# Identity made on chip, first weights requested sooner, tile 1's normalisation moved, and the sums over partition groups moved from TensorE to VectorE

**Profiler page.** How to read it: one execution, slowest core, us unless ns; L and a number is a source line. 1 busy time by engine, 2 the same in 40 slices (tenths; PEclk the granted TensorE clock), 3 DMA queues, 4 the chain that set the end, 5 groups by cost and what they waited for, 6 DMA issues and landing times.

```text
span 941.5 us, 16121 instructions; the slowest of 8 cores (938.7 to 941.5 us)
## 1 busy us (share of the span) xinstructions
PE 922.2 (98%) x4666; PEld 436.0 (46%) x4666; DVE 589.7 (63%) x993; ACT 426.7 (45%) x1103; POOL 430.8 (46%) x375
## 2 busy tenths in 40 slices
PE   5999999999999999999999999999999999999997
PEld 3544444444444444444444444444444444444443
DVE  3485687968868786786845555464555645555435
ACT  4363545454454535545264354544545355353312
POOL 6342434554343444436536363544535535355342
PEclk9999999999999999999999999999999999999999
DMA  9998344496233352524979434233243324441152
GB/s 181 189 193 219 112 118 135 107 171 187 68 135 107 96 134 92 176 69 108 223 163 188 148 113 134 83 120 112 92 134 126 99 90 114 111 135 46 57 146 112
DMA packets 62022, 121.05 MB, mean 129 GB/s; under 512 B 6624, under 2 KB 35680, under 8 KB 61936
## 3 DMA queue, kind: packets, MB, share of 16 engines
q1 hardware_dynamic: 53024, 103.10, 36.6%
q0 software_dynamic: 8912, 16.91, 12.3%
HBM read 103.34 MB, written 33.55 MB: 145 GB/s over the span
## 4 chain that ended last, share of the span: by engine, by line
PE 94%; DMA 2%; DVE 1%; issue 1%; ACT 1%; POOL 0%; DVEq 0%; SPq 0%; POOLq 0%; ACTq 0%
PE psG L446 57%; PE psO L589 22%; PE psG L546 12%; PE psG L559 2%; DMA Win<-win 1%; PE psG L589 1%; DMA ring<-x 1%; DVE tmpw L798 0%; PE psG L523 0%; ACT xs L625 0%; DVE hT L732 0%; DVE hT L752 0%; PE psG L533 0%; PE psG L568 0%; POOL small L955 0%
## 5 line engine op out<-in xcount | busy, mean ns | idle before, releaser
L446 PE MATMUL psG<-hT,Win 128*128 128x512 bf16 (+1 forms) x2592 | 571.7, 377 | 3.7 <-DMA Win<-win 2.8
L446 PEld LDWEIGHTS psG<-hT,Win 128*128 128x128 bf16 x2592 | 251.3, 98 | 288.4 <-issue 6.9
L991 POOL TENSOR_TENSOR ring<-ring,tmpo 128x1024 f32<-128x1024 f32 x60 | 147.9, 2465 | 84.2 <-DVE tmpo L920 84.2
L700 ACT ACTIVATE tmpo<-psO 128x1024 f32<-128x1024 f32 x60 | 61.2, 1020 | 122.9 <-PE psO L589 122.8
L589 PE MATMUL psO<-Wout,yT 128*128 128x512 bf16 x512 | 115.7, 379 | 0.0
L985 POOL TENSOR_TENSOR small<-small 128x1 f32<-128x1 f32 x64 | 42.9, 670 | 157.1 <-DVE small L896 154.2
L546 PE MATMUL psG<-Wv,hT 128*128 128x512 bf16 x512 | 113.1, 379 | 0.2 <-DVE tmpa L851 0.2
L625 ACT ACTIVATE xs<-ring,small 128x256 bf16<-128x256 f32 x224 | 93.5, 497 | 26.3 <-POOL small L955 26.3
L589 PE MATMUL psO<-Win,yT 128*128 128x512 bf16 x464 | 104.9, 379 | 0.0
L673 ACT ACTIVATE vbuf<-psG,small 128x512 bf16<-128x512 f32 x64 | 46.3, 773 | 119.3 <-DVE small L836 119.3
L980 POOL TENSOR_TENSOR yT<-tmpa,tmps 128x512 bf16<-128x512 f32 x64 | 80.7, 1271 | 32.9 <-DVE tmps L842 32.5
(11 more groups left out here) (87 smaller groups left out, 778.4 us busy)
## 6 DMA issues: line engine op xcount, KB each, us to landing
ring<-x SPq DMA_DIRECT2D x72, 512.0 KB, 5.2
ring<-x SPq DMA_DIRECT2D x224, 128.0 KB, 4.1
x<-ring SPq DMA_DIRECT2D x32, 512.0 KB, 3.8
out<-ring SPq DMA_DIRECT2D x31, 512.0 KB, 2.8
Win<-win POOLq DMA_DIRECT2D x8, 512.0 KB, 13.3
Win<-winz POOLq DMA_DIRECT2D x8, 512.0 KB, 14.0
Wout<-wout POOLq DMA_DIRECT2D x4, 512.0 KB, 21.5
Wv<-winv POOLq DMA_DIRECT2D x4, 512.0 KB, 15.5
```

What stands on the lines that cost most here:

```text
L446: i = e.matmul(out=dst, lhsT=Win[:, slot, dk, :], rhs=rhs[:, dk, :], start=(dk == 0), stop=(dk == 7))
L700: e.activation(out=tmpo[nOut[s] % 2][:, :], in_=pso(k, j), func=AF.Square, scale=RD, accum_out=c_pss(k, j)).then_inc(a_po, 1)
L991: e.tensor_tensor(out=x_in[:, :], in0=x_in[:, :], in1=tmpo[n % 2][:, :], op=ALU.add).then_inc(g_add, 1)
```

**Timings so far.**

- Measured times, us: 943.84, 1021.27, 1055.78
- Profiled execution: its own time, us: 943.01
- Profiled execution: span of the slowest core, us: 941.5
- Spans of the 8 cores, us: 938.7 to 941.5
- Granted TensorE clock, core 0: 0.997
- TensorE matmul busy: 922.2 us, 98% of the span
- VectorE busy: 589.7 us, 63%
- ScalarE busy: 426.7 us, 45%
- GpSimd busy: 430.8 us, 46%

**Task.**

```python
def rmsnorm(x, g):
    y = x * lax.rsqrt(jnp.mean(x * x, axis=-1, keepdims=True) + EPS)
    return y * g

def even_layer(h, w_in, conv_w, pool_w, pool_scale, w_out):
    proj = h @ w_in                                   # 1024 -> 3072
    xa, gb, gc, za, xp, zp = jnp.split(proj, 6, axis=-1)
    ya = short_gated_conv(xa, gb, gc, conv_w) * jax.nn.silu(za)   # gb * conv3(gc * xa)
    yb = multiscale_pool(xp, pool_w, pool_scale) * jax.nn.silu(zp)
    return jnp.concatenate([ya, yb], axis=-1) @ w_out

def odd_layer(h, w_in, ln_g, ln_b, w_s, b_s, w_out):
    u, v, z = jnp.split(h @ w_in, 3, axis=-1)         # 1024 -> 3072
    v = layernorm(v, ln_g, ln_b)
    sv = tril(w_s) @ v + b_s                          # per head, chunks of 128 tokens
    return (u * sv * jax.nn.silu(z)) @ w_out

for i in range(DEPTH):                                # DEPTH = 2
    h = rmsnorm(x, pre_norm[i])
    m = even_layer(h, ...) if i % 2 == 0 else odd_layer(h, ...)
    x = x + rmsnorm(m, post_norm[i])
```

**Patch.** Four things are changed.

- The identity matrix for TensorE's transposes is no longer loaded and cast; GpSimd writes it with one `affine_select`. The constants lose 128 columns.
- In the first block the request for the first input weights no longer waits until row group 1 has landed, and the second stands behind the reciprocal root of row group 1; later weight requests are reordered, and the loads of tile 1 wait for one more weight request. TensorE does four more warming matmuls before the second half-width pair.
- Within tile 0's block the steps are reordered: squares of tile 1 stand ahead of some of tile 0's steps, folds of the pooling weights stand later, and VectorE does its part of `("B", 0, 2)` at `("late", 0, 2)`, behind the transposes of tile 1.
- The sum over the four partition groups is done on VectorE: four copies bring the groups to partitions 0 to 31, and one reduction adds them. GpSimd adds epsilon and takes the power on 32 partitions, and three copies on VectorE (`vb`) bring the result back to the other groups. The steps are placed anew in the blocks of both layers.

```diff
@@ -18,7 +18,7 @@
 NA = 112
-NA2 = 384
+NA2 = 256
 RING = 6
@@ -35,11 +35,12 @@
     st = [("ldp", 0, 0), ("ldp", 0, 1), ("ldp", 0, 2), ("ldp", 0, 3), ("ldp", -1, 0),
-          ("sq", 0, 0), ("var", 0, 0), ("w0", 0, 0), ("w0", 0, 1), ("sq", 0, 1), ("var", 0, 1), ("pre", 0, 0), ("sq", 0, 2), ("var", 0, 2),
+          ("sq", 0, 0), ("var", 0, 0), ("w0", 0, 0), ("sq", 0, 1), ("var", 0, 1), ("w0", 0, 1), ("pre", 0, 0), ("sq", 0, 2), ("var", 0, 2),
           ("pre", 0, 1), ("tr", 0, 0), ("sq", 0, 3), ("var", 0, 3), ("tr", 0, 1), ("pre", 0, 2),
-          ("pre", 0, 3), ("tr", 0, 2), ("tr", 0, 3), ("wx", 0, 0), ("plw", 0, 0), ("w0", 0, 3),
-          ("sq", -1, 0), ("var", -1, 0), ("pre", -1, 0), ("w0", 0, 4), ("w0", 0, 2), ("wx", 0, 1), ("w0", 0, 6), ("w0", 0, 7),
+          ("pre", 0, 3), ("tr", 0, 2), ("tr", 0, 3), ("w0", 0, 3), ("w0", 0, 4),
+          ("sq", -1, 0), ("var", -1, 0), ("pre", -1, 0), ("wx", 0, 0), ("plw", 0, 0), ("w0", 0, 2), ("wx", 0, 1), ("w0", 0, 6), ("w0", 0, 7),
           ("w0", 0, 5), ("wx", 0, 2), ("w0", 0, 9), ("w0", 0, 10)]
@@ -71,23 +72,23 @@
-            st += [("A", 0, 0), ("tr", -1, 0), ("fold", 0, 0), ("ldp", 1, 0), ("ldp", 1, 1)]
-            st += [("A", 0, 1), ("A", -1, 0), ("A", -1, 1), ("conv", 0, 0), ("conv", 0, 1)]
+            st += [("A", 0, 0), ("tr", -1, 0), ("ldp", 1, 0), ("ldp", 1, 1)]
+            st += [("A", 0, 1), ("fold", 0, 0), ("A", -1, 0), ("A", -1, 1), ("conv", 0, 0), ("conv", 0, 1)]
             st += [("w0", 0, 8), ("wx", 0, 3), ("w0", 0, 11)] + [("wout0", 0, q) for q in range(4)]
...
             st += [("sq", 1, 1), ("var", 1, 1), ("fold", 0, 2), ("pre", 1, 0), ("pre", 1, 1)]
-            st += [("A", 0, 3), ("A", -1, 3), ("sq", 1, 2), ("var", 1, 2), ("tr", 1, 0), ("tr", 1, 1), ("B", -1, 2), ("fold", 0, 3)]
-            st += [("sq", 1, 3), ("var", 1, 3), ("pre", 1, 2), ("conv", 0, 3), ("B", 0, 2), ("pre", 1, 3), ("tr", 1, 2)]
-            st += [("tr", 1, 3), ("B", -1, 3), ("B", 0, 3)]
+            st += [("A", 0, 3), ("sq", 1, 2), ("var", 1, 2), ("A", -1, 3), ("tr", 1, 0), ("tr", 1, 1), ("B", -1, 2)]
+            st += [("sq", 1, 3), ("var", 1, 3), ("pre", 1, 2), ("fold", 0, 3), ("pre", 1, 3), ("conv", 0, 3), ("B", 0, 2), ("tr", 1, 2)]
+            st += [("tr", 1, 3), ("late", 0, 2), ("B", -1, 3), ("B", 0, 3)]
         elif k == 1:
...
             st += [("pst", p, 1)] + mid2 + [("B", k, 1)] + nxt(("ssum", 0), ("var", 0), ("sq", 2))
-            st += [("A", k, 2)] + nxt(("sq", 3), ("pre", 0), ("pre", 1)) + [("out", p, 2), ("pvar", p, 2), ("conv", k, 2)]
-            st += [("pst", p, 2)] + mid3 + nxt(("tr", 0)) + [("B", k, 2)] + nxt(("ssum", 1), ("var", 1), ("tr", 1))
+            st += [("A", k, 2)] + nxt(("sq", 3), ("vb", 0), ("pre", 0), ("pre", 1)) + [("out", p, 2), ("pvar", p, 2), ("conv", k, 2)]
+            st += nxt(("ssum", 1), ("var", 1)) + [("pst", p, 2)] + mid3 + nxt(("tr", 0)) + [("B", k, 2)] + nxt(("vb", 1), ("tr", 1))
             st += [("A", k, 3)] + nxt(("pre", 2), ("pre", 3), ("tr", 2), ("tr", 3), ("gm", 0))
@@ -95,7 +96,7 @@
             st += prv(("pst", 0)) + mid1
-            st += [("A", k, 1)] + nxt(("pre", 0), ("pre", 1)) + [("conv", k, 1)]
+            st += [("A", k, 1)] + nxt(("vb", 0), ("pre", 0), ("pre", 1)) + [("conv", k, 1)]
             st += prv(("out", 1), ("pvar", 1)) + nxt(("sq", 2)) + prv(("pst", 1)) + mid2
@@ -104,7 +105,7 @@
             st += prv(("out", 2), ("pvar", 2)) + [("conv", k, 2)] + [("setup1", 2, 0), ("setup2", 2, 0)] * (k == 2)
-            st += prv(("pst", 2)) + mid3 + nxt(("pre", 2), ("pre", 3)) + [("B", k, 2)]
+            st += prv(("pst", 2)) + mid3 + nxt(("vb", 1), ("pre", 2), ("pre", 3)) + [("B", k, 2)]
             if k == NT - 1:
@@ -120,14 +121,14 @@
             st += [("S", k, 0), ("yh", k, 0), ("pst", p, 1)] + mid2 + [("wout1", k, 0)]
-            st += [("S", k, 1), ("H", k, 1), ("yh", k, 1), ("wout1", k, 1)] + nxt(("sq", 2))
-            st += [("S", k, 2), ("H", k, 2), ("yh", k, 2), ("wout1", k, 2)] + nxt(("ssum", 0), ("var", 0), ("sq", 3))
+            st += [("S", k, 1), ("H", k, 1)] + nxt(("ssum", 0), ("var", 0)) + [("yh", k, 1), ("wout1", k, 1)] + nxt(("sq", 2))
+            st += [("S", k, 2), ("H", k, 2), ("yh", k, 2), ("wout1", k, 2)] + nxt(("sq", 3), ("vb", 0))
             st += [("out", p, 2), ("pvar", p, 2)] + nxt(("pre", 0), ("pre", 1)) + [("pst", p, 2)] + mid3 + [("wout1", k, 3)]
             st += [("S", k, 3), ("H", k, 3), ("yh", k, 3)] + nxt(("tr", 0), ("ssum", 1), ("var", 1))
-            st += [("S", k, 4), ("H", k, 4), ("yh", k, 4)] + nxt(("tr", 1), ("pre", 2), ("pre", 3))
-            st += [("S", k, 5), ("H", k, 5), ("yh", k, 5)] + nxt(("tr", 2))
-            st += [("out", p, 3), ("pvar", p, 3)] + nxt(("tr", 3), ("gm", 0)) + [("pst", p, 3)]
-            st += [("S", k, 6), ("H", k, 6), ("yh", k, 6)]
+            st += [("S", k, 4), ("H", k, 4), ("yh", k, 4)] + nxt(("vb", 1), ("pre", 2), ("pre", 3), ("tr", 1))
+            st += [("S", k, 5)] + nxt(("tr", 2)) + [("H", k, 5), ("yh", k, 5)]
+            st += [("out", p, 3), ("pvar", p, 3)] + nxt(("tr", 3)) + [("pst", p, 3)]
+            st += [("S", k, 6), ("H", k, 6), ("yh", k, 6)] + nxt(("gm", 0))
             st += [("S", k, 7), ("H", k, 7), ("yh", k, 7)]
@@ -135,13 +136,13 @@
             st += [("V", k, 3), ("vn", k, 3)] + nxt(("ssum", 0), ("var", 0)) + [("out", p, 1), ("pvar", p, 1)]
-            st += [("H", k, 0), ("pst", p, 1)] + mid2 + [("S", k, 0), ("yh", k, 0)] + nxt(("pre", 0))
+            st += [("H", k, 0), ("pst", p, 1)] + mid2 + [("S", k, 0), ("yh", k, 0)] + nxt(("vb", 0), ("pre", 0))
             st += [("S", k, 1), ("H", k, 1), ("yh", k, 1)] + nxt(("pre", 1))
...
             st += [("S", k, 3), ("H", k, 3), ("yh", k, 3)] + nxt(("ssum", 1), ("var", 1))
-            st += [("S", k, 4), ("H", k, 4), ("yh", k, 4)] + nxt(("pre", 2))
+            st += [("S", k, 4), ("H", k, 4), ("yh", k, 4)] + nxt(("vb", 1), ("pre", 2))
             st += [("S", k, 5), ("H", k, 5), ("yh", k, 5)] + nxt(("pre", 3), ("tr", 2))
@@ -217,6 +218,7 @@
         cst2 = sb("cst2_sb", [128, NA2], F32)
+        gat = sb("gat", [32, 2, 4, 8], F32)
         onesf = sb("onesf", [128, 128], F32)
...
@@ -265,9 +267,8 @@
         rcnt = lambda g: small[:, 282 + g * 16:298 + g * 16]
-        identf = cst2[:, 0:128]
-        maskv = cst2[:, 128:256]
-        blk = cst2[:, 256:384]
+        maskv = cst2[:, 0:128]
+        blk = cst2[:, 128:256]
@@ -297,7 +298,7 @@
         parts = {"A": ("xa", "gc", "za", "gb"), "B": ("xp", "zp"), "fold": ("f0", "f1"), "V": ("v0", "v1"), "H": ("z", "u"),
-                 "S": ("s",), "tr": ("t",), "ssum": ("q",), "setup1": ("r0", "r1")}
+                 "S": ("s",), "tr": ("t",), "setup1": ("r0", "r1")}
         units, nCh = [], {}
@@ -354,7 +355,7 @@
                     if s == ("ldp", 1, 0):
-                        e.wait_ge(s_w0[6], 16)
+                        e.wait_ge(s_w0[7], 16)
                     if s == ("ldp", 1, 2):
@@ -365,12 +366,10 @@
                                         ).then_inc(loaded(kind, k, u)[0], 16)
-                    if s == ("ldp", 0, 0):
-                        e.dma_start(out=cst2[:, 0:128], in_=cst2_d[:, 0:128]).then_inc(s_id, 16)
                     if s == ("ldp", 0, 1):
...
                     if s == ("ldp", 1, 3):
-                        e.dma_start(out=cst2[:, 128:384], in_=cst2_d[:, 128:384]).then_inc(s_blk, 16)
+                        e.dma_start(out=cst2[:, :], in_=cst2_d[:, :]).then_inc(s_blk, 16)
                         e.wait_ge(s_wo0[1], 16)
@@ -432,8 +431,6 @@
                     e.wait_ge(d_hT, nHT[q])
-                elif part == "q":
-                    e.wait_ge(d_var, nSum1["var", q[1], q[2]])
                 elif part == "r0":
@@ -491,6 +488,7 @@
                     if k == 0 and j == 3:
+                        warm(4)
                         first_half(1)
@@ -515,13 +513,6 @@
                               k if s == ("A", k, 0) and i == 0 else None).then_inc(p_ch, 1)
-                elif kind == "ssum":
-                    if k == NPE and j == 0:
-                        e.wait_ge(s_blk, 16)
-                    e.wait_ge(a_sq, nSq["sq", k, 2 * j + 1])
-                    bank_free(s, "q")
-                    e.matmul(out=bank(s, "q")[:, 0:8], lhsT=blk, rhs=c_ss(k, 8 * j, 8 * j + 8), start=True,
-                             stop=True).then_inc(p_ss, 1)
                 elif kind == "fold":
@@ -618,9 +609,10 @@
                     rows = HAL if k < 0 else 128
+                    xi = xs[(nXs["sq", k, j] - 1) % 4]
                     e.wait_ge(g_r, nVar[var_of(k, j)])
-                    xi = xs[(nXs["sq", k, j] - 1) % 4]
                     if k >= NPE:
+                        e.wait_ge(d_vb, 3 * (2 * (k - NPE) + j // 2 + 1))
                         for g in range(4):
@@ -706,11 +698,30 @@
                 l = layer_of(k)
-                if kind == "var" and k >= NPE:
-                    lo, hi = vcols(k, j)
```

(58 more changed lines are left out.)

**Effect.** Change in run time: +7.2%.

The changed kernel takes 1012.5 us (median) against 945.3 us for the kernel before: the ratio is 1.072, 95% interval 1.070 to 1.074. The medians are over all six executions of each kernel; the ratio leaves out those in which a die was granted a lower clock, and without them the median before is 944.3 us.

A forecast was written before the change was run, and what follows sets the result against it. TensorE, hardly idle from about 20 us on, was taken as the bound. 943.0 less 4.0 (sums), 1.5 (start) and 2.0 (tile 1), plus 2.0 given back, made 937.5 us, range 933.5 to 942.5 us.

The forecast's parts named there:

- 0.1 us for each small operation: Sums on VectorE: eight small operations per sum in place of one, at a pitch near 0.1 us.
- 1.5 us for their lateness: VectorE's extra operations shift the scaling TensorE needs: 0.25 us for each of six tiles, 1.5 us given back.
- The strongest way to the other side: VectorE waits in order for GpSimd's power; scaling of 14 tiles some 0.8 us late, 11 us lost: 946.5 us.
- Slower by over 2%: Whole kernel: the outcome of losing more than 2% of the time, given a chance of 0.02.
- The 4.0 us for TensorE's sums: Taking 28 fp32 group sums off TensorE saves 0.14 us each, 4.0 us, all on the path.
- 1.5 us for the start: First block: earlier first weights save 0.5 us, four warm matmuls may save 1 us of slow clock.
- 2.0 us for tile 1: Squares and scaling placed earlier remove most of TensorE's 1.6 and 0.7 us waits near 66 and 71 us.
- 0.5 us for late weights: Given back: weights now arrive late for a TensorE that runs ahead, 0.5 us.

**Why the prediction was wrong, and by which step.**

**The main cause.** Seven small copies per sum were added to VectorE, and three of them stand on the way to ScalarE's scaling of the next tile. A copy of 32 x 8 fp32 elements takes 0.16 us alone, but one that is due while GpSimd runs a wide addition, product or scaling (128 x 512 or 128 x 1024 elements in SBUF) does not finish before that is done: up to 2.29 us here, 0.73 us as a mean for the three, and 39 of the 40 copies back above 0.25 us ended within 0.03 us of such an instruction's end. ScalarE, in order, waited for them, what stood behind its scaling came late, and TensorE waited 2.4 to 4.3 us ahead of each of the tiles 2 to 15. Made as reductions over an axis of one element, in the same places with the same waits, the seven operations took 0.15 us each and the kernel 950.9 instead of 1012.5 us. Of this difference of 62 us TensorE's waiting was 44 us and its slower clock behind the waits 18 us. The three copies back alone changed in this way gave 956.1 us. The same copies held nearly as long (0.69 us as a mean), but with TensorE's sums and with nobody waiting for them, gave 944.0 us. So it takes both: a copy that is held, and an engine that waits for it. The wait alone does little: ScalarE waited 177.7 us for the copies, and still 102.9 us for the reductions.

The Trainium skill states this in "SBUF — State Buffer", section "Who interferes with whom": VectorE and GpSimd share a pair of SBUF ports that one of them takes for a whole instruction; copies that run in a two-port mode need it, and a `tensor_reduce` on trn2 never does. The trace agrees: a copy ended 0.03 us behind GpSimd's addition, and three reductions ran in 0.52 us under one. Where it says that whoever comes second is blocked for the whole instruction, one place differs: with the copies placed earlier, 34 of them lay inside GpSimd's one-column powers, by the profile's rough spans of that engine, and were not held (0.160 to 0.164 us).

**The step that failed: 0.1 us for each small operation.** The prediction took eight of them per sum at about 0.1 us from start to start, and put 1.5 us for their lateness into the sum. Measured were 3.5 us per sum for the seven copies alone, 98 us for 28 sums; even where nothing held them they started 0.18 to 0.19 us apart. In place of the 1.5 us for lateness the holding alone cost 61.6 us (1012.5 against 950.9 us), and the sums on VectorE with their new order of steps 72.6 us (against 939.9 us). The prediction did not ask what runs on GpSimd beside them. The trace of the kernel before had the warning. VectorE's additions in the trailing sums, groups by shape:

```profile
L798 DVE TENSOR_TENSOR tmpw<-tmpw 128x520 f32<-128x520 f32 x8 | 5.6, 700 | 1.2 <-DVE tmpw L798 0.5
L798 DVE TENSOR_TENSOR tmpw<-tmpw 128x516 f32<-128x516 f32 x8 | 18.3, 2284 | 0.8
```

Two shapes that differ by four elements, 0.70 and 2.28 us. Six of the eight longer ones began 0.6 us into a GpSimd addition of 128 x 1024 elements (L991) and took 2.67 us; the one that stood free took 0.70. A mean three times that of its twin points to a wait inside the instruction, which no view of waits lists.

**The strongest way to the other side was seen, at a sixth of its size.** The prediction named VectorE's in-order wait for the power and late gains, 0.8 us per tile and 11 us in all. In the changed kernel a steady tile is 4 us (layer 1, 61.3 against 57.3) to 5.5 us (layer 0, 61.0 against 55.5) longer. The order was right: the power ready at 238.4 us, the copies reached at 240.7. What was missing were the 2.3 us that one of them was held, ScalarE's in-order queue, which passed the delay on to VectorE (4.11 us waiting for an activation), and the clock, which fell to 0.53 behind a wait of 3.2 us and cost 1.5 to 1.7 us more.

**The chances.** Slower by over 2% had 2 in 100. Every term was worked out in single microseconds, but the trace before showed a slack of only 0.11 us ahead of TensorE (the gain at 180.91 us, its use at 181.02), and 28 round trips between three in-order engines depend on one price. The copies back were held 1.7 us per sum beyond their 0.16 us each, 47 us in all, and 2% of the time is only 19 us.

**The 4.0 us for TensorE's sums: right.** The prediction took 0.14 us for each. In the later tiles of layer 1, where TensorE waits for nothing in either kernel, the one with reductions has 57.04 us per tile and those with TensorE's sums 57.31: 0.27 us for two sums, 0.135 us each.

**The first block: right in sum, with two terms that missed in opposite directions.** The prediction gave 1.5 us for the start, 2.0 us for tile 1, less 0.5 us for late weights. With only the first block changed the kernel took 939.9 us beside 943.4, and its first gain operation came 3.0 us earlier. The start alone brought more than its 1.5 us: the second half-width pair began at 18.92 instead of 20.47 us, and its 48 matmuls took 5.40 instead of 7.07 us, the clock of 15 to 25 us being 1.00 instead of 0.84. Of these 3.2 us some 2.7 were left at 50 us. Tile 1 brought only some 0.2 us more: its waits fell from 1.59 and 0.70 us to one of 0.90, but one of 1.16 us for pooling weights was new, more than the 0.5 us allowed. That the sum came out is luck in part. The first weights were requested 0.8 us sooner, not 1.4, and landed no sooner (15.7 against 15.5 us); the second landed at 18.6 instead of 20.2. No run tells the warming matmuls from the changed requests.

**What stays open.** With reductions the kernel is 11 us above the one with sums on TensorE: 2.0 us before tile 2's gain, 5.6 us between tiles 2 and 3, 3.8 us at the layer change. Moving the operations back earlier did not take them away (952.3 us). The kernel with TensorE's sums, the new order of steps and copies that nobody waits for loses at the same places, 1.0, 1.4 and 4.1 us, and takes 944.0 us. So about 4 of the 11 us may come with the order and VectorE's added work, above all at the layer change. For the rest the longer chain (gather, sum, epsilon, power, copy back) where there is least slack is a likely reason, but it was only argued; no run changed the chain at these places alone.

**What to carry to other kernels.**

Before a small operation goes to VectorE, look at what GpSimd runs at that time: a plain copy from SBUF to SBUF can be held for the length of GpSimd's instruction, and a form that is not held (here a reduction over one element) costs about the same when alone, 0.15 against 0.16 us. Count what the held result releases rather than the busy time it adds: 95 us of copies cost 4 us where nobody waited, and the 61 us of the three copies back cost 56 us where ScalarE did. A long wait is no proof either: with reductions ScalarE waited 103 us, and the kernel was 11 us above its best. When two groups of the same operation differ several times in their mean, compare their minimum, median and maximum before using any of them as a price.

**What the runs showed of the hardware that was not expected.**

- A `tensor_copy` of 32 x 8 fp32 elements on VectorE took 160 ns at least and 2292 ns at most, by what GpSimd was doing; a `tensor_reduce` of the same elements 147 to 152 ns as a mean.
- Held copies ended 0.02 to 0.03 us behind the end of GpSimd's instruction, 39 of the 40 copies back above 0.25 us, whether that read two tensors from SBUF (32) or one (7). 34 copies inside GpSimd's one-column powers (rough spans) were not held.
- GpSimd's power of 8 columns did not become cheaper on fewer partitions: 1657 ns as a mean on 128 x 8 before, 1657 as a median and 1761 as a mean on 32 x 8 after.
- After a 3.2 us pause TensorE's granted clock was low, 0.82 and then 0.53, for nearly 5 us, and 16 matmuls began where 23 fit. Pauses of 2.4 to 4.3 us were followed by this 13 times of 14; after one of 3.18 us the clock stayed at 1.00.
